# A routed mixture of experts on one core: a seventh visit with 64 places, loads that wait for the stored rows, and a transpose moved by one visit

## What was changed

Seven in place of six of the visits have 64 places, so visit 9 is now one of them. Unit 13 of the ring, and with it every unit behind it in SyncE's queue, is issued only when all 512 rows have been stored to DRAM. The transpose of `weighted` moves from visit 0, between the two halves of the gate product, to visit 1, behind the down product of visit 0; it goes to bank 7 in place of bank 4, so TensorE's wait for `weighted_T_ready` ahead of the first transpose into bank 4 is gone, and a wait until the slot numbers have left bank 7 comes instead. ScalarE's copy of it moves along.

```diff
-IN_ORDER, FEW_VISITS = 3, 6
+IN_ORDER, FEW_VISITS = 3, 7
...
                 elif s == XT:
                     sp.wait_ge(logits_T_psum, 1)
+                    sp.wait_ge(rows_stored, 16 * NT)
                 elif s == ROUTE:
...
             for e in range(E):
-                if e == 0:
-                    actv.wait_ge(weighted_psum, 1)
-                    actv.activation(weighted_T[:, :, :], bank4(4), ACT.Copy).then_inc(weighted_T_ready, 1)
                 if e:
                     act_transposed(e - 1)
                 silu(e)
...
                 if e + 1 < E:
                     first_half_of_x(e + 1)
+                if e == 1:
+                    actv.wait_ge(weighted_psum, 1)
+                    actv.activation(weighted_T[:, :, :], bank4(7), ACT.Copy).then_inc(weighted_T_ready, 1)
...
                 gate_or_up(e, GATE, 0)
                 if e:
-                    if e == 1:
-                        pe.wait_ge(weighted_T_ready, 1)
                     transpose_act(e - 1)
                 else:
                     pe.wait_ge(value_ready, 1)
...
                     slot_sums(WIDE, E, half_onehot, half_onehot_ready, value).then_inc(slot_psum, 1)
-                    pe.wait_ge(weighted_ready, 1)
-                    for i in range(NT):
-                        last = pe.transpose(bank[4][:, i * P:(i + 1) * P], weighted[:, i, :], ident)
-                    last.then_inc(weighted_psum, 1)
                 pe.wait_ge(x_in_ready[1], e + 1)
                 gate_or_up(e, GATE, 1)
                 if e:
                     down(e - 1)
+                if e == 1:
+                    pe.wait_ge(weighted_ready, 1)
+                    pe.wait_ge(slots_ready, 2)
+                    for i in range(NT):
+                        last = pe.transpose(bank[7][:, i * P:(i + 1) * P], weighted[:, i, :], ident)
+                    last.then_inc(weighted_psum, 1)
                 if 0 < e < E - 1:
                     transpose_x(e + 1)
```

## The program it belongs to

```python
h = x + pool_mixer(rmsnorm(x, mix_norm), pool_w, pool_scale)
xt = rmsnorm(h, ffn_norm)
gl = xt @ w_group_router + b_group_router            # 4 groups
gsel, pg = argmax(gl), softmax(gl)[gsel]
el = (xt @ w_expert_router + b_expert_router)[gsel]  # 4 experts of that group
vals, idx = top_k(el, 2)
wk = softmax(vals) * pg
for e in range(16):
    act = silu(xt @ w_gate[e]) * (xt @ w_up[e]) * comb[:, e]
    y = y + act @ w_down[e]
out = rmsnorm(h + y, final_norm)
```

## Baseline

| | |
|---|---|
| median of 3 runs | 335.07 us (334.54 to 335.08) |
| profiled execution: its own time, its span | 333.3 us, 331.5 us |
| TensorE busy | 301.7 us, 91% of the span |
| TensorE busy in 80 to 300 us | all of it, at a granted clock of 1.00 |
| TensorE busy in 60 to 62, 62 to 66, 66 to 71 us | 1.06, 3.06 and 3.19 us |
| DMA moved in 50 to 56, 60 to 62, 62 to 66 us | 423, 51 and 242 GB/s |
| DMA moved in 100 to 120, 160 to 180, 200 to 220 us | 401, 398 and 389 GB/s |
| DMA moved in 240 to 260, 260 to 280, 280 to 300 us | 393, 388 and 382 GB/s |
| DMA moved in 290 to 292, 294 to 296, 298 to 300 us | 408, 363 and 211 GB/s |
| gather and scatter queue, 241.3 to 252.2 us (results of visit 9, tokens of visit 13) | 0.50 MB |
| the same queue, 286.9 to 298.6 us (results of visit 13 alone) | 0.24 MB |

### One profiled run, no edit

The page is one execution under the profiler, slowest core; times in us unless marked ns, Lnnn a source line. Parts: engine busy times, 40 slices in busy tenths (PEclk is TensorE's granted clock), DMA queues, the critical chain, the costliest instruction groups (busy, mean ns, idle before and its releaser), DMA issues.

```text
span 331.5 us, 9720 instructions
## 1 busy us (share of the span) xinstructions
PE 301.7 (91%) x4337; PEld 242.5 (73%) x4337; DVE 91.0 (27%) x248; ACT 81.3 (25%) x215; POOL 39.5 (12%) x55
## 2 busy tenths in 40 slices
PE   4799889779999999999999999999999999997380
PEld 1698639779999999999999999999855445442120
DVE  0664586700202020202020110202111101112795
ACT  4526671011212121203031211212221202211141
POOL 4000000310202010110102020202022111101042
PEclk9999978999999999999999999999999999999876
DMA  7999999599999999999999999999999999984905
GB/s 287 378 422 420 425 417 424 221 346 376 421 371 418 379 418 386 418 384 408 393 399 400 395 412 371 419 369 419 366 417 374 376 381 416 418 369 174 414 37 223
DMA packets 21069, 123.16 MB, mean 372 GB/s; under 512 B 2982, under 2 KB 4150, under 8 KB 8224
## 3 DMA queue, kind: packets, MB, share of 16 engines
q1 hardware_dynamic: 16896, 110.67, 83.9%
q0 software_dynamic: 3120, 8.17, 7.1%
q10 hardware_dynamic: 1008, 3.67, 2.8%
HBM read 115.27 MB, written 9.70 MB: 377 GB/s over the span
## 4 chain that ended last, share of the span: by engine, by line
PE 77%; DMA 14%; ACT 3%; DVE 2%; issue 2%; SPq 0%; POOL 0%; POOLq 0%; DVEq 0%; ACTq 0%
PE bank L1121 28%; PE bank L1118 17%; PE bank L1112 17%; DMA normed_rows<-ring 5%; PE bank L1014 4%; PE bank L1098 3%; DMA ring<-expert_parts 3%; DMA gx<-normed_rows,slots 3%; DMA h<-in_x 3%; PE bank L1106 2%; PE bank L1270 2%; ACT gx L502 1%; DMA expert_parts<-yrow,half_slots 1%; PE bank L1003 1%; ACT ring L563 1%
## 5 line engine op out<-in xcount | busy, mean ns | idle before, releaser
L1121 PE MATMUL bank<-ring,x_in 128*32 128x128 f32 x960 | 108.7, 273 | 0.0
L1118 PE MATMUL bank<-ring,x_in 128*32 128x384 f32 x960 | 107.4, 488 | 0.0
L1121 PEld LDWEIGHTS bank<-ring,x_in 128*32 128x32 f32 x960 | 103.1, 110 | 0.0
L876 DVE COPY yrow<-bank 32x128 f32<-32x128 f32 (+2 forms) x46 | 18.5, 402 | 141.9 <-PE bank L1121 103.0
L1121 PE MATMUL bank<-ring,act_in 128*32 128x128 f32 x480 | 54.0, 273 | 0.0
L1118 PE MATMUL bank<-ring,act_in 128*32 128x384 f32 x480 | 53.4, 486 | 0.0
L1121 PEld LDWEIGHTS bank<-ring,act_in 128*32 128x32 f32 x480 | 52.4, 110 | 0.0
L1112 PE MATMUL bank<-ring,x_in 128*32 128x256 f32 x768 | 44.2, 380 | 0.0
L1118 PEld LDWEIGHTS bank<-ring,x_in 128*32 128x32 f32 x960 | 37.4, 109 | 2.8 <-issue 1.7
L1112 PEld LDWEIGHTS bank<-ring,x_in 128*32 128x32 f32 x768 | 24.4, 110 | 15.7 <-issue 1.6
L597 ACT ACTIVATE yrow<-bank 32x128 f32<-32x128 f32 (+2 forms) x46 | 16.6, 360 | 66.7 <-PE bank L1121 47.3
(11 more groups left out here) (140 smaller groups left out, 234.4 us busy)
## 6 DMA issues: line engine op xcount, KB each, us to landing
ring<-in_w_gate SPq DMA_DIRECT2D x32, 1024.0 KB, 12.0
ring<-in_w_up SPq DMA_DIRECT2D x32, 1024.0 KB, 13.2
ring<-in_w_down SPq DMA_DIRECT2D x32, 1024.0 KB, 14.1
ring<-expert_parts SPq DMA_DIRECT2D x4, 1024.0 KB, 8.1
normed_rows<-ring ACTq DMA_DIRECT2D x4, 512.0 KB, 12.9
out<-h SPq DMA_DIRECT2D x4, 512.0 KB, 2.7
h<-in_x SPq DMA_DIRECT2D x2, 512.0 KB, 6.6
h<-in_x ACTq DMA_DIRECT2D x2, 512.0 KB, 6.3
```

What stands on the lines that cost most here:

```text
L876: ins = v.tensor_copy(yrow[rows_, e % 2, cols], src)
L1118: pe.matmul(dst[j * TILE:(j + 1) * TILE, 0:THREE], of_tile(j), w[:, 0:THREE], start=start, stop=stop)
L1121: last = pe.matmul(dst[CAP:P, j * QUARTER:(j + 1) * QUARTER], of_tile(j), w[:, THREE:HALF], start=start and j == 0, stop=stop, skip_group_ ...
```

## On the chip

The edit saved 0.91% of the run time.

The changed kernel takes 331.71 us (median of 14 runs, 330.74 to 333.66), beside 334.81 us for the kernel before in the same comparison (14 runs); the ratio is 0.9909 [0.9889, 0.9929] (in brackets the 95% interval), so it is faster by 3.1 us where 7.7 was forecast. The profiled execution took 331.06 us, with a span of 329.0 us (before: 331.5).

A forecast was written before the change was run, and what follows sets the result against it. TensorE, never idle from 71 us, was taken as the bound while weights keep up; 5.66 + 3.7 - 0.66 = 8.7 us saved, less 1 us for late units or a crowded end, gave 327.4 us, range 324.8 to 330.8.

The forecast's parts named there:

- The seventh visit takes off 5.66 us of TensorE's work: Visits: a wide visit takes 17.29 us, one with 64 places 11.63, so the seventh such visit takes off 5.66 us.
- The gather comes sooner with the loads held back: Head: rows stored by about 53 us, first gather issued at 58.2 and landed near 67, not 70.7, about 3.7 us sooner.
- The moved transposes cost 0.66 us, and TensorE's wait of 1.9 us ahead of them in visit 0 goes: Visits 0 and 1: the 1.9 us wait goes from visit 0; the transposes, 0.66 us, now lie where TensorE has no idle time.
- 1 us off for late weights and a crowded end: Last visits and end: 1 us taken off the forecast saving for late units or a crowded end.
- the 8.7 us of the sum: Whole kernel: 5.66 us from the seventh visit plus 3.7 from the sooner gather, less 0.66 for the transposes.
- some 5 us ahead of TensorE's end: End: the queues of loads fall quiet only at about 297 us, some 5 us before TensorE ends.
- the lead of the loads shrinks by another 2 MB: Visit 9: 11.63 us use 6.3 MB, far over the queues' 390 GB/s, so the ring's lead shrinks by another 2 MB.
- The gap at 60 to 66 us, which units 16 and 17 now partly fill, helps: Stream of weights after the head: units 16 and 17 partly fill its gap at 60 to 66 us, which helps; no size given.
- A branch for too many tokens in visit 9: Visit 9: if over 64 tokens, 12 rounds of 6.3 MB at about 16 us each bring about 515 us; slower given 0.13.

## Looking back

### Why the prediction was wrong

The main cause: the stream of weights is full from the start of the visits almost to their end, and in the changed kernel it sets how soon the last visits can be done. The kernel before lay only some 3 us above that. With both parts of the change the time fell by 3.1 us (331.71 beside 334.81 us, ratio 0.9909); with the same change and 3.1 MB of weights not loaded it fell by 7.1 us (ratio 0.9787), and the kernel before with those 3.1 MB not loaded did not move (ratio 0.9988). The queues moved 394 GB/s from 66 to 269 us before and 393 after, and the last unit of weights (1 MB) landed at about 301.3 us before and 301.4 us after.

- **The seventh visit takes off 5.66 us of TensorE's work: right.** Visits with 64 places took 11.62 us in the changed kernel as well, wide ones 17.29. Alone, this part made the kernel only 1.9 us faster.
- **The gather comes sooner with the loads held back: right, and more than forecast in the profiled execution.** The gathered rows were there at 65.71 us in place of 70.78, 5.1 us sooner against 3.7. The rows were stored by 54.6 us, where 53 was estimated, ahead of the slot numbers, and GpSimd's wait before its first gather ended with these. 1.8 us of the 5.1 come from slot numbers that were ready sooner, at 56.05 in place of 57.85 us, which was not forecast: the picking of visit 0's rows took 7.39 us at a granted clock of 1.00, and 9.01 us before. In two other executions with held loads, with a clock of 0.79 from 44 to 52 us, the rows came at 67.7 and 68.2 us, 3.1 and 2.6 sooner, and the gather itself took 9.48 and 9.79 us, not the 8.70 of the kernel before. So 3.7 was a fair size.
- **The moved transposes cost 0.66 us, and TensorE's wait of 1.9 us ahead of them in visit 0 goes: right.** They took 0.59 us in visit 1, and no such wait is left in the trace.
- **1 us off for late weights and a crowded end: this is the step that failed.** Of the 8.7 us of the sum 3.1 arrived, so this term, put at 1 us, was 5.6. In the traces TensorE's lead, 10.3 us where the rows of visit 13 are transposed, shrank to 4.2 us by waiting for weights, then to 2.0 us as the last scatter ran among the loads, 6.53 us in place of 4.29.
- **Why that step failed.** The prediction saw that the queues fell quiet at about 297 us, "some 5 us ahead of TensorE's end", and took these for slack. But the last unit of weights landed only at about 301.3 us, and TensorE got to it at about 304.0, so the slack was 2.7 us. The sum moved TensorE by nearly 9 us, and nothing moved the stream: the changed kernel's queues fell quiet at the same time, with 223 GB/s from 298 to 300 us as against 211 before. The prediction did see that each visit of 64 places uses weights faster than they come, and that the lead of the loads shrinks by another 2 MB, but it did not work out how much lead was left.
- **"The gap at 60 to 66 us, which units 16 and 17 now partly fill, helps": wrong.** The gap only moved. Before, the queues moved 51 and 82 GB/s from 60 to 64 us; after, 113 and 33 GB/s from 52 to 56 us, while all loads from unit 13 on (1 MB each; 13 to 15 were on their way before) waited for the stored rows. Summed over 44 to 66 us they moved 7.6 MB before and 7.3 MB after.
- **A branch for too many tokens in visit 9: it did not come.** The visit fits its 64 places, and the branch is not taken. (Its 12 rounds of about 16 us are 192 us, which makes 519 us and not the forecast's 515.)
- **TensorE's clock: the prediction had no term for it.** It went by one trace of the kernel before, in which the products on the first gathered rows ran at a granted clock of 1.00 and the next visit's rows were transposed 14.7 us later. In the trace of the kernel before with the 3.1 MB left out, whose head is the same, that stretch began at 0.50 and took 17.8 us. The changed kernel's trace has the full clock there, so the clock is not what it lost its lead to; but some 3 us of TensorE's time come and go between executions. One trace per kernel is kept, so how often is not shown.

In the profile of the kernel before it could have been read: a DMA share of 1.0 from 66 to 294 us, while the loads took 12 to 14 us in the median to land, and those issued from 252 to 273 us took 25 to 29. One unit of 1 MB at 400 GB/s takes 2.6 us, so about five lay in the queue in the middle of the kernel and about ten in the last visits (estimates). TensorE busy for 100% of a stretch and a queue share of 100% in the same stretch were here two limits a few microseconds apart, not one limit. The Trainium skill, on the page Perfetto Trace Analysis, section Roofline, says that a core working alone is bounded by its 16 DMA engines, at some 435 GB/s in all. The traces agree: no long stretch was above 430 GB/s, and with gathers and scatters among the loads it was about 395.

What stays open: how much of the 0.9 us between the changed kernel (ratio 0.9909 [0.9889, 0.9929]) and the one without held loads (0.9937 [0.9910, 0.9963]) is real. In the profiled pair 6.1 us of TensorE's lead went while it waited for weights and 2.2 us at the last scatter; no run took the scatter out of the loads by itself. A kernel that fills the gap in the stream, in place of moving it, was not tried; if the stream is the floor, it would gain up to the gap's length.

### What to carry to other kernels

Where an engine and the queues are both full, work out two ends, the engine's work and the bytes still to come over the rate of the stretch, and give a saving only down to the higher of the two. Read the slack not from when the queues fall quiet but from how far each unit lands ahead of its use in the last stages, and note that it must pay for the whole sum of the savings, once. To test it, leave out some bytes in the new kernel and in the old one: if only the new one moves, the stream has taken over.

### What the runs showed of the hardware

TensorE's clock fell while it waited for the first gathered rows, in some executions and not in others. In the kernel with held loads and moved transpose but six visits of 64 places (windows: length, TensorE and weight loads, VectorE, ScalarE, GpSimd, then granted clock, DMA share, GB/s):

```profile
66.00:70.00 4.00, 1.82 (x13) 1.56 (x17) 0.24 (x1) 0.88 (x4) 0.00 (x0) 0.73 1.03 309
70.00:74.00 4.00, 4.00 (x42) 3.45 (x38) 0.32 (x1) 0.16 (x1) 0.98 (x1) 0.50 0.99 406
74.00:78.00 4.00, 4.00 (x66) 3.55 (x62) 0.56 (x1) 0.00 (x0) 0.00 (x0) 0.92 1.03 355
```

After an idle time of 2.4 us TensorE ran at 0.50 (1.2 GHz) to about 75 us, and the stretch up to the next transposes of rows took 18.2 us; it took 14.7 in the kernel before, and 15.3 in the changed one, which has the moved transposes there too. After an idle time of 2.7 us it took 16.3 us in the kernel with the seventh visit alone and 17.8 us in the kernel before with fewer bytes, and after 4.9 us it took 17.2 us in the changed kernel without the held loads; in all three the clock was 0.50 from 72 to 74 us. With 1.8 us idle in the kernel before and 1.1 us in the changed one, and even with 2.1 us in the changed one with fewer bytes, the clock stayed at 1.00 (2.4 GHz). The kernel before is on both sides, 1.8 us and 1.00 in its own trace, 2.7 us and 0.50 in that with fewer bytes, with the same head. So a shorter wait for the gather saves more than itself, in executions in which the clock stays up. The Trainium skill, on the page TensorE: Matmul & The Clock Gate, section HAM oscillation — how this bites in real kernels, tells the same of waits for transfers between batches of products; the traces agree in kind, with these numbers.

Also not expected: a scatter of 64 tokens took 4.29 us beside queues that were emptying (211 GB/s from 298 to 300 us in the kernel before) and 6.53 us among the last loads (373 GB/s from 294 to 296 us in the changed one).
